# Attention heads taken two at a time, and a first weight unit split in halves

### What does this kernel compute?

```
# first layer: h + recurrent_block(rmsnorm(h, a_norm), a_w_in, ...)
u = x @ w_in                                   # 256x1024 @ 1024x2048
gate, rec = u[..., :D_RNN], u[..., D_RNN:]
rec = causal_depthwise_conv(rec, conv_w, conv_b)
h = rg_lru(rec, w_gate, b_gate, lam)
return (jax.nn.gelu(gate) * h) @ w_out

# second layer: 16 heads of 64, chunks of 64 queries, a band of 9 chunks
q = rmsnorm((rmsnorm(h, b_norm) @ b_w_q).reshape(bsz, s, 16, 64), b_q_norm)
sc = jnp.einsum('bhqd,bhkd->bhqk', qb, kb) * scale + bias     # per chunk
p = jax.nn.softmax(jnp.where(valid, sc, -jnp.inf), axis=-1)
o = jnp.einsum('bhqk,bhkd->bhqd', p, vb)
h = h + o @ b_w_o
```

### What does the change do?

At the start x is loaded in two halves by token, the first unit in two halves by channel, each with a semaphore of its own; the small loads leave GpSimd's queue, and ScalarE's queue now issues eleven instead of six. TensorE runs 18 products of the identity with itself ahead of the first transposes and four behind them, and the first unit goes slice by slice with both column groups in turn. ScalarE copies the gains, and its wait for the bias rows stands later. In the second layer's attention the heads go in pairs: the score products of both heads are issued in turn (first, first, second, second), and so are the value products; there are four probability buffers for three, the transposed probabilities have a tile of their own, and fills and weight splits are placed by pair. The diff, cut:

```diff
...
             return (XB, o) if o < 8 else (XB, (o - 8) % 8)
-        BY_POOL, BY_SP, BY_ACT = 5, 7, 6
+        BY_SP, BY_ACT = 7, 11
+        WARM_UP, WARM_KEEP = 18, 4
         ubr = area(S[2], 1024).rearrange("p (b n) -> p b n", b=4)
         def xnT(bank, k):
         def place_of(H):
+            if H < 16:
+                return prob4[:, H % 4, :], probT2[:, H % 2, :], H % 4
             if H < 32:
                 return prob3[:, H % 3, :], probT3[:, H % 2, :], H % 3
             return prob_me[:, H % 2, :], probT_me[:, H % 2, :], H % 3
             return 1 if H < 16 else 6 + out_of(H) % 2
-        FILL = [2, 2, 1, 1, 1, 1, 1, 1, 1, 1, 1, 1, 1, 1, 1, 2]
-        FILL_FROM = [sum(FILL[:h]) for h in range(17)]
-
-        SPLIT_AT = {0: U_K1 + 1, 2: U_V1, 4: U_V1 + 1, 7: U_O, 11: U_O + 1, 14: U_O + 2}
+        FILLS = [[2, 2], [1, 1], [1, 1], [1, 1], [1, 1], [2, 1], [1, 1], [1, 1]]
+
+        SPLIT_AT = {0: U_K1 + 1, 1: U_V1, 2: U_V1 + 1, 3: U_O, 5: U_O + 1, 6: U_O + 2}
         KV_BANKS = {U_K: (4, 6), U_V: (5, 7), U_K1: (5, 7), U_V1: (4, 6)}
         Q_BANKS = ((4, 0), (6, 1))
...
         @block.sync
         def _(sp):
-            sp.dma_start(res[:], A["x"][0].rearrange("(t p) n -> p t n", p=P)).then_inc(s_x, 16)
+            for t in range(TT):
+                sp.dma_start(res[:, t, :], A["x"][0][P * t:P * t + P, :]).then_inc(s_x[t], 16)
             def load(u, slot, value):
                 if value is not None:
                     sp.wait_ge(s_lo, value)
                 dst = raw[:, slot, :].rearrange("p (k n) -> p k n", k=w_units[u].shape[1])
+                if u == 0:
+                    for h in range(2):
+                        sp.dma_start(dst[:, 4 * h:4 * h + 4, :], w_units[u][:, 4 * h:4 * h + 4, :])\
+                          .then_inc(s_landed[slot] if h else s_w0, 16)
+                    return
                 if u in U_SWQ:
                     for h in range(2):
                         sp.dma_start(dst[:, :, P * h:P * h + P], w_units[u][:, :, h, :]).then_inc(s_landed[slot], 16)
             for u in range(N_UNITS):
                 load(u, u % SLOTS, u - SLOTS + 1 if u >= SLOTS else None)
                 if u == 0:
-                    for load_small in small_loads[BY_POOL:BY_POOL + BY_SP]:
+                    for load_small in small_loads[:BY_SP]:
                         load_small(sp)
                 if u == 3:
...
             def norm_hi(n, outs, bank=0):
                 act.wait_ge(s_xnT, XT_OF[n] + 1)
-                if n == 0:
-
-                    act.wait_ge(s_vec, 1)
                 i = 0
                 for X, row in outs:
                     for k in KO:
                                        scale=vecs[:, row + k:row + k + 1]).then_inc(s_xhi, 1)
                         i += 1
-            for load_small in small_loads[BY_POOL + BY_SP:]:
+            for load_small in small_loads[BY_SP:]:
                 load_small(act)
-            squares(SQ_NORM[0], res, lambda i: act.wait_ge(s_x, 16))
-            split(0)
-            norm_hi(0, [(XA, R_ANORM)])
-            split(1)
+            squares(SQ_NORM[0], res, lambda i: act.wait_ge(s_x[i // 2], 16))
+            for h, done in enumerate((s_hi0, s_hi)):
+                act.wait_ge(s_landed[0] if h else s_w0, 16)
+                at = slice(UNIT // 2 * h, UNIT // 2 * h + UNIT // 2)
+                act.activation(whi[:, 0, at], raw[:, 0, at], ACT.Copy).then_inc(done, 1)
+            act.wait_ge(s_vT, 1)
+            act.activation(vecs[:], PS[:, 6, 0:P], ACT.Copy).then_inc(s_gain, 1)
+            act.wait_ge(s_gain, 1)
+            act.wait_ge(s_xnT, XT_OF[0] + 1)
+            for k in range(KT):
+                if k >= 2:
+
+                    act.wait_ge(s_xlo, NORM_HI[0] + k - 1)
+                act.activation(XA[:, k, 0, :], resT(k), ACT.Copy, scale=vecs[:, R_ANORM + k:R_ANORM + k + 1])\
+                   .then_inc(s_xhi, 1)
+                if k == 4:
+                    split(1, part=0)
+            split(1, part=1)
             split(2)
+            act.wait_ge(s_vec, 1)
             act.wait_ge(s_sp0, 1)
             act.activation(sp_b[:], sp_a[:], ACT.Exp, scale=-1.0).then_inc(s_spz, 1)
...
             squares(SQ_NORM[1], xn, lambda i: act.wait_ge(s_mem, 16))
             split(U_GATE[0] + LEAD)
             conv_hi(3)
+
+            act.wait_ge(s_ew, 32)
             gate_out(0)
             for n in range(8):
             exps(0)
             exps(1)
-            for H in range(16):
-                if H in SPLIT_AT:
-                    split(SPLIT_AT[H] + LEAD, part=0)
-                if H + 2 < 16:
-                    exps(H + 2)
-                probs_out(H)
-                if H:
-                    attn_hi(H - 1)
-                if H == 1:
+            for p in range(8):
+                A, B = 2 * p, 2 * p + 1
+                if p < 7:
+                    exps(A + 2)
+                    exps(B + 2)
+                if p:
+                    attn_hi(A - 1)
+                probs_out(A)
+                if p == 0:
                     kq_square(KQ_K1)
-                if H == 3:
+                if p == 2:
+                    kq_evac(KQ_K1)
+                if p in SPLIT_AT:
+                    split(SPLIT_AT[p] + LEAD, part=0)
+                probs_out(B)
+                if p in SPLIT_AT:
+                    split(SPLIT_AT[p] + LEAD, part=1)
+                if p == 1:
                     kq_evac(KQ_Q1)
-                if H == 5:
-                    kq_evac(KQ_K1)
+                if p == 2:
                     values_out(U_V1, 1)
-                if H in SPLIT_AT:
-                    split(SPLIT_AT[H] + LEAD, part=1)
             attn_hi(15)
             unit_b(U_O + 3)
                                            xn[:, t, P * k:P * k + P], ident[:])
                 ins.then_inc(s_xnT, 1)
+            def keep_warm(n):
+
+                for _ in range(n):
+                    pe.matmul(PS[:, 7, 0:P], ident[:], ident[:], start=True, stop=True, skip_group_check=True)
+
             pe.wait_ge(s_ident, 2)
-            norm_T(0)
-
-            pe.wait_ge(s_small, 16 * (BY_SP + BY_ACT))
-            pe.wait_ge(s_small2, 16 * BY_POOL)
-            pe.transpose(PS[:, 6, 0:P], rows_in[:, 0, :], ident[:])
-            for r in range(2):
-                pe.transpose(PS[:, 6, P + 88 * r:P + 88 * r + 88], rows_in[0:88, 1 + r, :], ident[0:88, 0:88])
-            pe.transpose(PS[:, 6, 384:386], rows_in[0:2, 3, :], ident[0:2, 0:2]).then_inc(s_vT, 1)
-            unit_a(U_REC[0], G_REC[0], xready=NORM_HI[0])
+            keep_warm(WARM_UP)
+            for t in range(TT):
+                pe.wait_ge(s_xn, XN_OF[0] + t + 1)
+                for k in range(KT):
+                    ins = pe.transpose(resT(k)[:, P * t:P * t + P], xn[:, t, P * k:P * k + P], ident[:])
+                if t == 0:
+                    pe.wait_ge(s_small, 16 * (BY_SP + BY_ACT))
+                    pe.transpose(PS[:, 6, 0:P], rows_in[:, 0, :], ident[:])
+                    for r in range(2):
+                        pe.transpose(PS[:, 6, P + 88 * r:P + 88 * r + 88], rows_in[0:88, 1 + r, :], ident[0:88, 0:88])
+                    pe.transpose(PS[:, 6, 384:386], rows_in[0:2, 3, :], ident[0:2, 0:2]).then_inc(s_vT, 1)
+            ins.then_inc(s_xnT, 1)
+            keep_warm(WARM_KEEP)
+            u, g = U_REC[0], G_REC[0]
+            hi, lo = W8(whi, u % SLOTS), W8(wlo, u % SLOTS)
+            for k in range(KT):
+                if k % 4 == 0:
+                    pe.wait_ge(*((s_lo0, 1) if k == 0 else (s_lo, u + 1)))
+                pe.wait_ge(s_xlo, NORM_HI[0] + k + 1)
+                for m in range(2):
+                    for w, part in ((hi, 0), (hi, 1), (lo, 0)):
+                        ins = pe.matmul(PS[:, bank_of(g + m), 0:T], w[:, k, P * m:P * m + P], XA[:, k, part, :],
+                                        start=(k == 0 and part == 0 and w is hi), stop=(k == KT - 1 and w is lo),
+                                        skip_group_check=True)
+                    if k == KT - 1:
+                        ins.then_inc(s_step, 1)
             pe.wait_ge(s_tables, 16 * 4)
             pe.matmul(PS[0:16, 7, 0:384], relb[0:32, :], onehot[0:32, :], start=True, stop=True).then_inc(s_eps, 1)
                     ins = half_columns(U_K1, i, XA, k)
                 ins.then_inc(s_step, 1)
+            def score_pair(p):
+
+                A, B = 2 * p, 2 * p + 1
+                if p:
+
+                    pe.wait_ge(s_Sfree, A)
+                for last in range(2):
+                    for H in (A, B):
+                        at, bank = 64 * (H % 2), score_bank(H)
+                        q, k = (x[at:at + 64, H // 2, :] for x in (qT, kT))
+                        if not last:
+                            pe.matmul(PS[:, bank, 0:P], q[:, 0:P], k[:, 0:P], start=True, stop=False,
+                                      skip_group_check=True)
+                        else:
```

(136 more changed lines are left out.)

### What does the profiler show before the change?

One profiled execution on the slowest core, in us unless ns is written; L12 is line 12 of the kernel. 1 busy time (PEld: TensorE's weight loads), 2 busy tenths in 40 slices (PEclk: granted clock), 3 DMA queues, 4 the chain that ended last, 5 costly groups with the idle time before them and its releaser, 6 DMA issues. The chain is left out here.

```text
span 1073.5 us, 16449 instructions
## 1 busy us (share of the span) xinstructions
PE 1032.0 (96%) x6698; PEld 927.5 (86%) x6698; DVE 662.0 (62%) x950; ACT 556.9 (52%) x817; POOL 85.8 (8%) x109
## 2 busy tenths in 40 slices
PE   5989999999999989999999989999999989999997
PEld 5888899999987755798999979988899879999997
DVE  5769665555557665565555554455655658878775
ACT  6598454444446464454444454455644446655552
POOL 3510010000002210030000000000001600000000
PEclk9989999999999999999999989999999999999999
DMA  9545586555536331475555537543333534655531
GB/s 312 189 137 164 189 302 208 178 184 185 196 118 218 135 118 40 158 238 193 192 186 171 193 101 214 169 146 102 98 137 137 198 117 160 232 170 185 195 118 40
DMA packets 120307, 180.41 MB, mean 168 GB/s; under 512 B 3145, under 2 KB 93609, under 8 KB 120249
## 3 DMA queue, kind: packets, MB, share of 16 engines
q1 hardware_dynamic: 118435, 174.16, 49.3%
q0 software_dynamic: 1696, 5.39, 1.5%
q10 hardware_dynamic: 118, 0.05, 0.0%
HBM read 178.48 MB, written 1.10 MB: 167 GB/s over the span
## 5 line engine op out<-in xcount | busy, mean ns | idle before, releaser
L1037 PE MATMUL PS<-XA,whi 128*128 128x256 f32 x2544 | 468.0, 286 | 4.6 <-DVE XA L1610 3.2
L1559 DVE TENSOR_TENSOR wlo<-raw,whi 128x2048 fp32r<-128x2048 f32 x155 | 356.6, 2305 | 172.3 <-ACT whi L611 172.3
L1037 PEld LDWEIGHTS PS<-XA,whi 128*128 128x128 f32 x2544 | 402.9, 193 | 14.2 <-issue 10.6
L611 ACT ACTIVATE whi<-raw 128x2048 fp32r<-128x2048 f32 x155 | 295.7, 1910 | 138.6 <-PE PS L1082 103.6
L1037 PE MATMUL PS<-XA,wlo 128*128 128x256 f32 x1272 | 361.7, 284 | 0.0
L1037 PEld LDWEIGHTS PS<-XA,wlo 128*128 128x128 f32 x1272 | 245.9, 193 | 0.0
L1082 PE MATMUL PS<-whi,XB 128*128 128x512 f32 x736 | 209.0, 391 | 0.0
L1082 PEld LDWEIGHTS PS<-whi,XB 128*128 128x128 f32 x736 | 135.6, 188 | 26.6 <-issue 0.5
L1082 PE MATMUL PS<-wlo,XB 128*128 128x512 f32 x368 | 117.5, 390 | 0.0
L1082 PEld LDWEIGHTS PS<-wlo,XB 128*128 128x128 f32 x368 | 69.1, 188 | 14.6
L787 ACT ACTIVATE arena<-PS 128x256 f32<-128x256 f32 x64 | 24.2, 383 | 96.2 <-PE PS L1037 95.7
(11 more groups left out here) (221 smaller groups left out, 1108.7 us busy)
## 6 DMA issues: line engine op xcount, KB each, us to landing
raw<-in_w_up SPq DMA_DIRECT2D x32, 1024.0 KB, 5.4
raw<-in_w_down SPq DMA_DIRECT2D x32, 1024.0 KB, 5.0
raw<-in_w_ffn_up SPq DMA_DIRECT2D x22, 1024.0 KB, 5.0
raw<-in_w_in SPq DMA_DIRECT2D x21, 1024.0 KB, 5.2
raw<-in_w_ffn_down SPq DMA_DIRECT2D x11, 1024.0 KB, 4.9
raw<-in_a_w_in SPq DMA_DIRECT2D x8, 1024.0 KB, 8.3
raw<-in_w_kv SPq DMA_DIRECT2D x8, 1024.0 KB, 5.0
raw<-in_w_mem_kv SPq DMA_DIRECT2D x4, 1024.0 KB, 5.1
```

The lines of the kernel that those rows point to most:

```text
L611: act.activation(whi[:, s, :], raw[:, s, :], ACT.Copy).then_inc(s_hi, 1)
L1037: ins = pe.matmul(PS[:, bank_of(g), 0:T], w[:, k, P * m:P * m + P], X[:, k0 + k, part, :], start=(i == 0 and part == 0 and w is hi), stop= ...
L1559: dve.tensor_tensor(wlo[:, s, :], raw[:, s, :], whi[:, s, :].bitcast(F32), ALU.subtract).then_inc(s_lo, 1)
```

### What were the times without the change?

| what | before |
|---|---|
| median of 3 runs (lowest to highest) | 1074.75 us (1071.1 to 1075.03) |
| profiled execution, its own time | 1075.28 us |
| its span | 1073.5 us |
| TensorE busy | 1032.0 us (96%) |
| VectorE busy | 662.0 us (62%) |
| ScalarE busy | 556.9 us (52%) |
| DMA, mean over the span | 168 GB/s |

### What did the forecast say?

The prediction took TensorE to bound both places where the change acts, the start and attention. From 1074.75 us it took 4 and 5.5 us, giving about 1065 us, range 1058 to 1072.

### Did it help?

Run time went down by 1.6%.

The changed kernel takes 1056.12 us (median of 4 runs, 1055.21 to 1058.11) against 1074.89 us before: 0.9836 of the time, 95% interval 0.981 to 0.9862, or 18.8 us less. The prediction was 1065 us, 1058 to 1072.

The account below looks back on a forecast made before the run.

Parts of the forecast that it names:

- the two terms of the forecast: Kernel start, -4 us, and second-layer attention, -5.5 us, both taken as bound by TensorE.
- The start: From the first recurrent unit on: warm clock, work by slice and an earlier beginning; -4 us.
- The forecast for the first unit: First recurrent unit on TensorE: begins near 13 us, ends near 19.5, three products in 0.36 us.
- the list of what the change moves at the start: Warm-up products, loops by slice for both column groups, and eleven small loads instead of six delaying ScalarE's squares, 1.5 us.
- Attention: Score and value products of paired heads: 8 us off TensorE, 2 to 3 us left for waits; -5.5 us.
- The size of the overlap: Paired heads' products: eight passes take the time of five, 1.6 us for a pair's scores or values becomes about 1.1.
- its worth: Heads' products side by side in attention: 16 x 0.5 = 8 us off TensorE.
- the sign of the new order: Attention heads arriving in lumps, softmax work fitting into a shorter iteration: counted as a cost of 2 to 3 us.
- So the saving lies on the path: Attention stretch: TensorE works 70.16 of 77 us, VectorE and ScalarE only 43.50 and 40.65, so less TensorE work shortens it.
- 2 to 3 us for new waits: Attention: allowance for waits as heads arrive in lumps and softmax behind a pair must fit a shorter iteration.

### Why was the prediction wrong?

The direction and both places were right; the gain was 18.8 us, and the two terms of the forecast made 9.5 us.

**The start: 4 us forecast, about 8 measured.** The forecast for the first unit held nearly: it was to begin near 13 and end near 19.5 us, and it began at 14.29 and ended at 20.27, with three products in 0.36 us from the beginning. The step that failed is the list of what the change moves at the start: it had warm-up products, loops by slice, halves and small loads, and left out ScalarE's wait for the bias rows. ScalarE stood 8.56 us in that wait, but the forecast took TensorE as what bounds the start, and among TensorE's waits it shows late and as another thing: 4.00 us for VectorE's part of the gate input, with a stretch at the half clock behind it. **Moving that one wait alone in the old kernel took it from 1075.85 to 1069.3 us; putting it back in the new one cost 6.1 us.** All the rest of the new start brought the second layer's first scores forward by 2.35 us with the wait in its old place, and by 0.8 to 1.7 us on top of the moved wait: of the 3.8 us that the first unit won, 1.5 to 3.0 were lost again. In the changed kernel TensorE waits 2.01 us at the gate for VectorE's chain of splits and convolutions.

**Attention: 5.5 us forecast, 7.2 in the profiled run and some 10.5 at the clock of the kernel before.** The size of the overlap, its worth and the sign of the new order were all off. They missed in opposite directions, so it is luck that the term came as near as it did.

- The overlap was taken as five passes' time out of eight, 1.1 us for a pair's scores. It was four out of eight: 0.85 us for two heads' scores and 0.80 for two heads' values, where one head took 0.84 and 0.80 before. The trace of the kernel before showed it: its first two heads' scores, next to each other, took 0.94 us to the listed end of the last pass, where one head took 0.91 by that measure. With both products of one head issued ahead of the other's, the kernel took 1056.4 us, so issue in turn, the point of the diff, is not what does it: it is enough that the two heads stand next to each other. The Trainium skill, "TensorEngine Tiling (Array Packing)", section "Theoretical Speedup", gives up to 2x where a dimension is at most 64; the trace agrees, with two heads' scores in 0.85 us and one head's in 0.84.
- "So the saving lies on the path" failed. With the products of two heads apart in six of eight iterations, TensorE worked 66.67 us of a 71.35 us stretch; with all side by side 59.23 of 70.92. Seven microseconds less work gave 0.4 us; the rest became waits of TensorE, whose idle time was 11.7 us side by side and 4.7 apart. In the whole, with every pair but the first scores apart, the kernel took 1060.48 us, 1.0 us of it for three products of 8 columns that kept heads apart, so the overlap is worth 2 to 3.4 us. The Trainium skill, "TensorEngine Tiling (Array Packing)", section "PSUM Bottleneck", warns that packing speeds TensorE and not the reading of its results. The trace agrees that other engines hold TensorE up once it is relieved, but not on that reading alone: in the changed kernel it waits 3.4 us for VectorE's scaling of queries and keys, 3.7 us for ScalarE's copies of transposed probabilities, 1.9 us for normalisations and 1.6 us for a row maximum.
- The new order by pairs was booked as a cost, "2 to 3 us for new waits". It is the larger gain of the two. VectorE now normalises a pair one iteration before TensorE transposes it. **With that lead alone taken away the kernel took 1064.54 us, 8.4 us more**, the stretch 5.6 to 6.3 us more, and TensorE's transposes waited 6.7 us for copies of transposed probabilities instead of 1.2. The worth of the lead depends on the rest: with the products apart, by means of three fills (parts of other products) moved in between, it was 3.1 us by the medians and 3.8 by the stretch. Without both the stretch took 81.63 us, as much as before the change, but the moved fills are in that figure: with the lead kept, the stretch took 77.85 us with them and 73.53 with small products in their place.

The main causes of the 18.8 us are thus two: the moved wait (6.1 to 6.5 us) and the normalisation one pair ahead (5.6 to 6.3 us by the stretch, 8.4 by the medians). The overlap that the change is named for gives 2 to 3.4 us, and the remaining start 0.8 to 2.35 us. These add up to 14.5 to 20.7 us, each taken away alone, though the lead and the overlap work on each other. By the stretch, lead and overlap leave 2 to 3 of the 10.5 us in attention open. The four probability buffers and the new places of fills and weight splits may hold them; they were not tried alone, nor were the warm-up products within the rest of the start.

### What carries over to other kernels?

Price every line of a diff that moves a wait, on each engine that carries it: a stand of an engine that is half idle can be the longest item of a stage, and the waits of the busiest engine show it late and under another name. Products that run side by side shorten the busiest engine only down to the pace of the chain that feeds it; see first who waits for whom once it is relieved. Where engines work in program order, issue each step one iteration ahead of its use: a late step on one engine holds up unrelated steps queued behind it on the next.

### What did the runs show of the hardware that was not expected?

- Products of two heads on different halves of the array overlapped in full in both orders of issue, 0.85 us in turn and 0.87 us head after head for scores that take 0.84 us for one head, and 0.80 and 0.81 us for values. With head after head the trace lists all four 128-column passes of the two heads (from 407.31 us) ahead of the 256-column ones (from 407.64), so the second head's first product starts before the first head's second, which stands ahead of it in the program.
- One small product over the whole array between the two heads, 8 columns wide, took 0.32 us from its start to the next one's and ended the overlap.
- A score and a value product of different heads that alternate did not overlap: 0.84 and 0.80 us one after the other (400.68 to 403.96 for two of each).
